# A two-layer hybrid trunk on eight cores: a new order of the opening loads and products, gate products on part of the rows in pairs, more split buffers, and new step lists

## The chip, the cores and the metric

One Trainium2 chip, all 8 cores, one program for each core and no traffic between them. The metric is device time in microseconds of the slowest core. Each core has TensorE (PE), VectorE (DVE), ScalarE (ACT), GpSimd (POOL) and SyncE (SP, which issues nearly all transfers here). Each engine runs its own list of instructions in order, and the lists meet only at semaphores.

## The reference

`DEPTH` is 2: layer 0 is of kind A, layer 1 of kind B. All arrays are float32, SEQ and D_MODEL are 1024.

```python
def _rglru_branch(xr, conv_w, conv_b, gx_w, gx_b, ga_w, ga_b, lam):
    xc = lax.conv_general_dilated(xr, ...) + conv_b            # causal, depthwise, 4 taps
    xb = xc.reshape(B, S, RG_BLOCKS, RG_BLOCK_WIDTH)           # 8 blocks of 96
    gate_x = sigmoid(einsum('bsnh,nhk->bsnk', xb, gx_w) + gx_b)
    gate_a = sigmoid(einsum('bsnh,nhk->bsnk', xb, ga_w) + ga_b)
    log_a = -RG_C * gate_a * softplus(-lam)
    a = exp(log_a)
    b = sqrt(-expm1(2.0 * log_a)) * gate_x * xc
    _, h = lax.associative_scan(combine, (a, b), axis=1)
...
mem_n = _rmsnorm(mem, mem_norm_g)
for layer in range(DEPTH):
    h = _rmsnorm(x, mix_norm_g[layer])
    mkv = mem_n @ w_mem_kv[layer]
    if layer < N_A_LAYERS:
        proj = h @ a_w_in[layer]                               # gate, xr, qm
        y = gelu(gate) * _rglru_branch(xr, ...)
    else:
        kv = _rmsnorm(x, kv_norm_g) @ w_kv_shared
        proj = h @ b_w_in[j]
        y = _sliding_window_attention(qs, shared_k, shared_v, b_sinks[j], pos_bias)
    y_mem = _memory_attention(qm, mk, mv)
    x = x + concatenate([y, y_mem]) @ w_out[layer]
    h = _rmsnorm(x, mlp_norm_g[layer])
    x = x + square(relu(h @ w1[layer])) @ w2[layer]
return _rmsnorm(x, final_norm_g)
```

## The kernel before

Every core owns 128 of the 1024 positions. The recurrence needs all positions before those, so each core computes the recurrent input and its gates (`xr`, `G`) over 1024 positions, and all else on a window of 192 (its own 128 and 64 before). The 768 channels of the recurrence are six tiles of 128 partitions.

**Two parts for each number.** Where precision matters, a value is cut into a rounded high part and the low rest (ACT makes the high part, DVE subtracts), and a product is three TensorE passes, high by high, high by low, low by high (`passes`, L596 to L600). So each 512 KB block of weights, a unit, goes through: a load by SP into a slot, `split_high` on ACT (L1060), `split_low` on DVE (L1382), 24 products on PE. A slot is free for the next unit when its products are done. For the first stretch there are five slots (`ring`); 4 more (`more`, over `HL`) open once the `xr` products are done, and 4 more (`convslots`) after the last gate product. The high parts have four buffers (`wh`).

**Layer 0 up to its output product (phase A).** `STAGES0` is the order on PE, `VECTOR_STEPS0` and `SCALAR_STEPS0` those of DVE and ACT; all three are tables written by hand. `xr j h` is a tile of the recurrent input for a half of the positions, 24 products of 128x512. `mk`, `mv` are the memory's keys and values, `qm` the memory queries, `S`, `T`, `PV` the memory attention. For each tile j: `scale` and `taps` (DVE, the convolution, after ACT's `seed`), `cut` (ACT and DVE, its two parts), `G j` (PE), `gates` and `root` (ACT), `decay` and `scan` (DVE). Then `gate j` (PE, the GeLU branch), `gelu`, `times`, `y`, and `mix_out`, the output product, which takes the tiles of y in the order 6 and 7, 0 to 2, 3, 4, 5.

**The gate products.** The 96-wide blocks don't fall on the 128-wide tiles. Output tile j of three needs the convolution's tiles `GATE_K[j % 3]` = (0, 1), (0, 1, 2), (1, 2); all products use 128 rows, though of the weights only 64 rows of the second tile are not zero in the outer kinds, and only 32 rows of each of the two outer tiles in the middle kind. `gates(j)` (L614 on) makes, for each half and each of the two gates, 2 or 3 times three products of 128x512.

**The opening.** SP loads x tile by tile, mixed with the memory and the first units. `first_stages` (from L610) goes through the eight tiles of x: ACT makes the high part and the square of a tile, DVE the low part and the sum of squares, PE the products of both halves of `xr 0` and, behind them, those of `mk 0` (`MEM_BEHIND`). When the sum of squares is whole, `ns` and `nsb` turn it into the scale of each position; nothing that came from `xr` can be used before that.

**The end of phase A.** Tile 5 goes through the recurrence in halves (`decay 5 h`, `scan 5 h`); `gate_end` multiplies the tiles of y when the last GeLU is there.

## Time and profile before

| | us |
|---|---|
| median of 3 runs | 523.63 |
| lowest, highest | 522.56, 524.52 |
| time of the profiled execution | 524.58 |
| its span (core 5, the slowest; the cores lie between 518.0 and 522.8) | 522.8 |
| busy: PE, PE's weight loads, DVE, ACT | 486.3, 427.1, 422.7, 359.0 |
| granted TensorE clock, mean of the cores | 0.984 to 0.990 |

The profiled execution's time is its span and 1.8 us around it. A row of the timeline gives start, duration, engine, line, what is written and read; rows that follow one another alike are merged into one with a count. A product's duration holds its way through the array, so the spacing of starts, not the duration, is what a product costs in a row of products.

### The profile page before, as it was taken

Reading aid. Unit: us, or ns where it says so; the run is one execution under the profiler, and the core shown is the slowest. Engines: PE = TensorE matmul, PEld = TensorE weight load, DVE = VectorE, ACT = ScalarE, POOL = GpSimd, SP = SyncE. Lnnn points to the kernel's source line nnn. Section 1 sums busy time; section 2 is a strip of 40 time slices with the busy share of each in tenths; the row PEclk is TensorE's granted clock in tenths of the full one; section 3 lists DMA queues with packets and bytes.
Section 4 is the critical chain, followed back from the end, with each engine's and each line's share of the span. In section 5 each row is a group of like instructions: output and inputs, shape, how many; then the busy total and the mean of one; then the engine's idle time right before and its main releaser. Section 6 shows DMA issues by size and latency. Waiting matters only on the chain.

```text
span 522.8 us, 7588 instructions; the slowest of 8 cores (518.0 to 522.8 us)
## 1 busy us (share of the span) xinstructions
PE 486.3 (93%) x2782; PEld 427.1 (82%) x2782; DVE 422.7 (81%) x640; ACT 359.0 (69%) x553; POOL 2.7 (1%) x12
## 2 busy tenths in 40 slices
PE   1789999999999896999999999999999979999994
PEld 0567888788888796999999999999976758888883
DVE  1776678788798988999999967676888789899983
ACT  5772246665788974876766656564897789999772
POOL 0000000000000001000000000000000000000000
PEclk9999999999999978999999999999998999999998
DMA  8942453032664492769777777767994589999951
GB/s 231 263 162 81 132 116 122 0 122 79 203 185 140 158 299 89 229 189 289 237 235 235 224 232 234 227 228 235 265 307 157 169 275 296 327 335 320 323 208 40
DMA packets 39936, 107.17 MB, mean 205 GB/s; under 512 B 3900, under 2 KB 16604, under 8 KB 39900
## 3 DMA queue, kind: packets, MB, share of 16 engines
q1 hardware_dynamic: 37408, 104.79, 63.5%
q10 hardware_dynamic: 2492, 1.90, 2.2%
q8 instruction: 22, 0.36, 0.3%
q14 instruction: 14, 0.11, 0.1%
HBM read 103.99 MB, written 1.11 MB: 201 GB/s over the span
## 4 chain that ended last, share of the span: by engine, by line
PE 84%; DVE 6%; DMA 4%; ACT 2%; issue 2%; SPq 1%; ACTq 0%; DVEq 0%
PE bank L678 21%; PE bank L598 15%; PE bank L599 14%; PE bank L600 14%; PE bank L679 10%; DMA Xp<-xT 4%; PE bank L706 3%; PE bank L661 1%; DVE ringl L1382 1%; PE bank L878 1%; DVE morel L1382 1%; PE bank L790 1%; PE bank L730 1%; SPq L515 1%; ACT wh L1060 1%
## 5 line engine op out<-in xcount | busy, mean ns | idle before, releaser
L1060 ACT ACTIVATE wh<-ring 128x1024 fp32r<-128x1024 f32 (+2 forms) x53 | 53.5, 1020 | 27.4 <-DMA ring<-wst 20.9
L1382 DVE TENSOR_TENSOR ringl<-ring,wh 128x1024 fp32r<-128x1024 f32 (+2 forms) x53 | 62.0, 1180 | 5.9 <-ACT wh L1060 5.1
L598 PE MATMUL bank<-HL,wh 128*128 128x512 f32 (+1 forms) x112 | 44.7, 399 | 15.7 <-DVE ringl L1382 11.5
L1382 DVE TENSOR_TENSOR morel<-more,wh 128x1024 fp32r<-128x1024 f32 (+1 forms) x45 | 53.3, 1209 | 3.2 <-ACT wh L1060 2.4
L1060 ACT ACTIVATE wh<-more 128x1024 fp32r<-128x1024 f32 (+1 forms) x45 | 46.2, 1045 | 8.9 <-PE bank L679 5.8
L678 PE MATMUL bank<-HLw,wh 128*128 128x384 f32 x176 | 50.9, 361 | 0.8 <-DVE CS L1382 0.8
L678 PE MATMUL bank<-hid,wh 128*128 128x384 f32 x176 | 50.5, 359 | 0.0
L600 PE MATMUL bank<-HL,ringl 128*128 128x512 f32 (+1 forms) x112 | 42.3, 378 | 0.0
L599 PE MATMUL bank<-HL,wh 128*128 128x512 f32 (+1 forms) x112 | 42.3, 377 | 0.0
L1068 ACT ACTIVATE half<-bank 128x192 f32<-128x192 f32 x52 | 17.1, 328 | 35.1 <-PE bank L679 33.7
L598 PEld LDWEIGHTS bank<-HL,wh 128*128 128x128 f32 x112 | 21.4, 191 | 22.3 <-issue 12.1
L678 PEld LDWEIGHTS bank<-HLw,wh 128*128 128x128 f32 x176 | 33.0, 188 | 1.0 <-issue 1.0
L678 PEld LDWEIGHTS bank<-hid,wh 128*128 128x128 f32 x176 | 33.0, 188 | 0.0
L1382 DVE TENSOR_TENSOR CS<-convslots,wh 128x1024 fp32r<-128x1024 f32 x26 | 31.5, 1221 | 1.4 <-ACT wh L1060 0.3
L1519 DVE TENSOR_TENSOR mt<-bank,half 128x192 f32<-128x192 f32 x44 | 15.6, 354 | 20.0 <-ACT half L1068 19.8
L1060 ACT ACTIVATE wh<-convslots 128x1024 fp32r<-128x1024 f32 x26 | 27.3, 1052 | 3.6 <-PE bank L679 2.4
L679 PE MATMUL bank<-hid,ringl 128*128 128x192 f32 x112 | 28.1, 251 | 0.0
L1467 DVE SCALAR_TENSOR_TENSOR C<-XR,col,C 128x1024 f32<-128x1024 f32 x18 | 23.1, 1284 | 4.2 <-ACT C L1075 3.7
L679 PE MATMUL bank<-HLw,ringl 128*128 128x192 f32 x104 | 26.0, 250 | 0.0
L600 PEld LDWEIGHTS bank<-HL,ringl 128*128 128x128 f32 x112 | 21.4, 191 | 4.0
L599 PEld LDWEIGHTS bank<-HL,wh 128*128 128x128 f32 x112 | 21.4, 191 | 3.8 <-issue 0.2
L679 PE MATMUL bank<-HLw,CS 128*128 128x192 f32 x96 | 24.1, 251 | 0.0
(356 smaller groups left out, 1415.3 us busy)
## 6 DMA issues: line engine op xcount, KB each, us to landing
ring<-wst SPq DMA_DIRECT2D x79, 512.0 KB, 4.9
more<-wst SPq DMA_DIRECT2D x64, 512.0 KB, 8.1
convslots<-wst SPq DMA_DIRECT2D x41, 512.0 KB, 5.3
Xp<-xT SPq DMA_DIRECT2D x8, 512.0 KB, 13.5
Hw<-HL SPq DMA_DIRECT2D x2, 768.0 KB, 5.4
C<-memT SPq DMA_DIRECT2D x2, 512.0 KB, 14.9
X<-xwin SPq DMA_DIRECT2D x1, 768.0 KB, 6.4
bias<-rep ACTq DMA_DIRECT2D x2, 384.0 KB, 11.9
```

The lines of the kernel that those rows point to most:

```text
L515: sync.dma_start(Xp[:, k, :], xT[:, k, :]).then_inc(x_loaded[k], 16)
L598: T.matmul(out, lh, rh, start=first, stop=False)
L599: T.matmul(out, lh, rl, start=False, stop=False)
L600: return T.matmul(out, ll, rh, start=False, stop=last)
L678: T.matmul(bank_of(g)[:, 0:2 * WIN].rearrange("p (a t) -> p a t", a=2), high(u)[:, ks], pair, start=first, stop=False)
L679: return T.matmul(bank_of(g)[:, 0:WIN], low(u)[:, ks], hi, start=False, stop=last)
L706: ins = T.matmul(bank_of(g)[:, 0:256], memx[:, k, m * P:m * P + P], slot(u)[:, k % 4 * 256:k % 4 * 256 + 256], start=k == 0, stop=k == KT - 1)
L1060: A.activation(high(u)[:, cs], slot(u)[:, cs], ACT.Copy).then_inc(unit_hi, 1)
L1068: A.activation(half[:, n % 2, :], ready(g)[:, WIN:2 * WIN], ACT.Copy).then_inc(half_taken, 1)
L1382: V.tensor_tensor(low(u)[:, cs], slot(u)[:, cs], as32(high(u)[:, cs]), ALU.subtract).then_inc(unit_split, 1)
L1467: ins = V.scalar_tensor_tensor(C[:, j, :], XR[:, tap:tap + S], col[:, tap, j:j + 1], C[:, j, :], ALU.mult, ALU.add)
L1519: empties(g, V.tensor_tensor(dst, bank_of(g)[:, 0:WIN], half[:, HALVED[g] % 2, :], ALU.add))
```

## The change

- **Opening.** The first load is a quarter of unit 0 (the weights for tiles 0 and 1 of x), then tile 0 of x in two halves, tile 1, the rest of unit 0, unit 1 (`xr 1`), tiles 2 to 7, and only then the memory. Tile k of x is now loaded next to where its parts go (`raw(k)`), the last one over `Y`. `first_stages` runs `xr 0` and `xr 1` side by side (`FIRST_PASSES`); `mk 0` comes after `nsb`, and ACT scales the memory in one step after the last tile of x.
- **Gate products.** The full 128-row tile comes as before (`whole`). A product with 64 or 32 rows that count is issued on those rows only (`partial`), those of the two gates one after the other on different rows and into different banks. For the outer kinds the second gate needs the halves of a convolution tile on the other partitions: `swap_halves` copies them by four transfers of 256 KB, before the loads of `xr 4` and of `gate 2` in SP's list. `load_gates` loads a gate unit in three pieces.
- **More buffers** for high parts: four (`wide_g`, over `HL`) from `gate 0` until `w1 8`.
- **ACT** loads the square root's table ahead of the wait for its input (`root_table`).
- **Finer steps at the end.** `gate_end` is cut into the GeLU's last step and `y_times` for each part of y; tile 5 is multiplied straight from the scan's result, without the copy.
- **New tables** for the three engines; in layer 1, `BT 2` on ACT is moved two steps ahead. `toep` moves from `Hq` to `Y`, so the wait for it moves from `cut 2` to the first `PV`.

```diff
-MEM_BEHIND = ((), (), (0, 1), (2,), (3,), (4,), (5,), (6, 7))
+FIRST = 2
+FIRST_PASSES = [(j, k) for j in range(2) for k in range(FIRST)] + [(j, k) for k in range(FIRST, KT) for j in range(2)]
...
-    ('xr', 0, 0), ('xr', 0, 1), ('ns', 0), ('mk', 0, 0), ('mk', 0, 1), ('nsb',), ('xr', 1, 0), ('msum',), ('mk', 1, 0), ('xr', 1, 1), ('qm', 0, 0), ('toep',), ('mv', 0),
...
+    ('xr', 0, 0), ('xr', 0, 1), ('ns', 0), ('xr', 1, 0), ('xr', 1, 1), ('nsb',), ('mk', 0, 0), ('msum',), ('xr', 2, 0), ('xr', 2, 1), ('mk', 0, 1), ('qm', 0, 0),
+    ('mk', 1, 0), ('qm', 0, 1), ('toep',), ('mv', 0), ('S', 0, 0), ('S', 0, 1), ('G', 0), ('xr', 3, 0), ('S', 0, 2), ('S', 0, 3), ('mk', 1, 1), ('xr', 3, 1), ('G', 1),
...
+HIGHS_GATE = 4
...
+               (SPLITN["gate", 0], SPLITN["w1", 8], HIGHS_GATE))
...
+SWAP_BEFORE = [("xr", 4), ("gate", 2)]
...
+            def swap_halves(i):
+
+                sync.wait_ge(conv_split, 2 * (3 * i + 1) + 2)
+                if i:
+                    sync.wait_ge(lru_gated, 4)
+                    sync.wait_ge(bank_done, DONE["G", 2, 1, 1] + 1)
+                for n, (to, of) in enumerate(((slice(64, P), slice(0, 64)), (slice(0, 64), slice(64, P)))):
+                    for part, src in enumerate((conv_high[1], conv_low[1])):
+                        sync.dma_start(as32(swap[i][to, part, :]), as32(src[of, :])).then_inc(swapped[n], 16)
...
+                        for a in range(3):
+                            for which in range(2):
+                                (rows, xh, xl), ns = pieces[which], slice(blocks[which] * P, blocks[which] * P + P)
+                                ins = T.matmul(out[which], (lo if a == 2 else hi)[rows, ns], (xl if a == 1 else xh)[rows, hs],
+                                               start=first and a == 0, stop=last and a == 2)
+                                if a == 2:
+                                    ins.then_inc(bank_done if last else rows_done, 1)
+
+                    if full == 1:
+
+                        top, tail = (slice(0, 32), conv_high[2], conv_low[2]), (slice(96, P), conv_high[0], conv_low[0])
+                        partial((top, tail), (2, 3), True, False)
+                        whole(False, False)
+                        rows_met[0] += 2
+                        pe.wait_ge(rows_done, rows_met[0])
+                        partial((tail, top), (2, 3), False, True)
+                    else:
+
+                        whole(True, False)
+                        pe.wait_ge(swapped[full // 2], 32 * (i + 1))
+                        here, there = (slice(0, 64), slice(64, P)) if full == 0 else (slice(64, P), slice(0, 64))
+                        partial(((here, conv_high[1], conv_low[1]), (there, swap[i][:, 0, :], swap[i][:, 1, :])), (2, 2), False, True)
...
+            def root_table():
+
+                n = primed[0]
+                primed[0] += 1
+                A.activation(unused[:, n:n + 1], gain[:, 0, 0:1], ACT.Sqrt)
...
-                if h != 0:
+                if h != 0 and j < LT - 1:
                     dve.wait_ge(lru_done, count)
                     V.tensor_copy(Y[:, j, :], scanned[:, WINDOW]).then_inc(lru_kept, 1)
...
+                if part[-1] == LT - 1:
+                    dve.wait_ge(lru_done, 2 * LT)
+                    value = scanned[:, WINDOW].unsqueeze(1)
```

**DVE in the opening.** `HL` is the low part of a tile of x, `tmp` the sum of squares, `ringl` the low part of a unit. Before:

```order
L1672 SCALAR_TENSOR_TENSOR HL<-Xp,gain,HL 128x1024
L1382 TENSOR_TENSOR ringl<-ring,wh 128x1024
L1672 SCALAR_TENSOR_TENSOR HL<-Xp,gain,HL 128x1024
L1677 TENSOR_TENSOR tmp<-tmp 128x1024
L1672 SCALAR_TENSOR_TENSOR HL<-Xp,gain,HL 128x1024
L1677 TENSOR_TENSOR tmp<-tmp 128x1024
```

and now:

```order
L1790 TENSOR_TENSOR ringl<-ring,wh 128x256
L1794 SCALAR_TENSOR_TENSOR HL<-Xp,gain,HL 128x512 x2
L1800 SCALAR_TENSOR_TENSOR HL<-Xp,gain,HL 128x1024
L1804 TENSOR_TENSOR ringl<-ring,wh 128x768
L1494 TENSOR_TENSOR ringl<-ring,wh 128x1024
L1810 TENSOR_TENSOR tmp<-tmp 128x1024
L1800 SCALAR_TENSOR_TENSOR HL<-Xp,gain,HL 128x1024
L1810 TENSOR_TENSOR tmp<-tmp 128x1024
```

The low parts of units 0 and 1 now stand among the first tiles; from the third tile on each has its two steps, as before.

**PE at the first gate product.** `CS` holds the high parts of the convolution, `low1` the low part of its tile 1, `swap0` the halves on the other partitions. Before, the first gate of the first half and the start of its second gate:

```order
L598 MATMUL bank2<-CS,wh 128x512
L599 MATMUL bank2<-CS,wh 128x512
L600 MATMUL bank2<-CS,ringl_49 128x512
L598 MATMUL bank2<-CS,wh 128x512
L599 MATMUL bank2<-low1_70,wh 128x512
L600 MATMUL bank2<-CS,ringl_49 128x512
L598 MATMUL bank3<-CS,wh 128x512
L599 MATMUL bank3<-CS,wh 128x512
```

and now the whole of the first half, both gates:

```order
L656 MATMUL bank6<-CS,wh 128x512
L657 MATMUL bank6<-CS,wh 128x512
L658 MATMUL bank6<-CS,ringl_49 128x512
L656 MATMUL bank7<-CS,wh 128x512
L657 MATMUL bank7<-CS,wh 128x512
L658 MATMUL bank7<-CS,ringl_49 128x512
L715 MATMUL bank6<-CS,wh 128x512
L715 MATMUL bank7<-swap0_77,wh 128x512
L715 MATMUL bank6<-low1_75,wh 128x512
L715 MATMUL bank7<-swap0_77,wh 128x512
L715 MATMUL bank6<-CS,ringl_49 128x512
L715 MATMUL bank7<-swap0_77,ringl_49 128x512
```

The first half takes 12 products on 128 rows before; now 6 on 128 rows, then 6 on 64 rows that alternate between bank6 and bank7, with the wait for the swap between them.

**DVE at the end of phase A**, from the second half of tile 5's scan. Before:

```order
L1496 SCALAR_TENSOR_TENSOR tmp_61<-tmp_61 128x512 [waits decay_sqrt,decay_half]
L1499 TENSOR_TENSOR tmp_61<-tmp_61,keepc 128x4 [waits dve_own]
L1501 SCALAR_TENSOR_TENSOR tmp_61<-tmp_61 128x512 [waits lru_gated]
L1504 SCALAR_TENSOR_TENSOR scanned<-tmp_61,scanned 128x512 [waits lru_done,dve_own]
L1507 COPY Y<-scanned 128x192 [waits lru_done]
L1534 SCALAR_TENSOR_TENSOR mt<-mt,bias 128x576 [waits gate_tanh]
L1539 SCALAR_TENSOR_TENSOR Y<-mt,Y 128x192 [waits lru_kept,dve_own]
L1539 SCALAR_TENSOR_TENSOR Y<-mt,Y 128x192 [waits lru_kept] x2
L1544 TENSOR_TENSOR YHL<-Y,YHL 128x192 [waits y_hi] x3
L1382 TENSOR_TENSOR ringl<-ring,wh 128x1024 [waits unit_hi]
```

and now:

```order
L1606 SCALAR_TENSOR_TENSOR tmp_61<-tmp_61 128x512 [waits decay_sqrt,decay_half]
L1609 TENSOR_TENSOR tmp_61<-tmp_61,keepc 128x4 [waits dve_own]
L1611 SCALAR_TENSOR_TENSOR tmp_61<-tmp_61 128x512 [waits lru_gated]
L1614 SCALAR_TENSOR_TENSOR scanned<-tmp_61,scanned 128x512 [waits lru_done,dve_own]
L1657 SCALAR_TENSOR_TENSOR Y<-mt,scanned 128x192 [waits lru_done,gate_ended]
L1662 TENSOR_TENSOR YHL<-Y,YHL 128x192 [waits y_hi] x3
```

The copy is gone, and the GeLU's last step (`mt<-mt,bias`) and two of the three products of y now stand ahead of this half.

## Rows read from the trace of the kernel before

**Rows 1.** The page, 40 slices of the span: busy tenths of PE.

```profile
PE   1789999999999896999999999999999979999994
```

**Rows 2.** Stretches: us, then busy us (instructions) of PE, PEld, DVE, ACT, POOL; clock, DMA share, GB/s.

```profile
41.00:101.90 60.90, 60.90 (x302) 50.45 (x301) 44.00 (x88) 29.60 (x48) 0.00 (x0) 1.00 0.35 97
101.90:157.70 55.80, 55.80 (x290) 46.15 (x289) 46.42 (x50) 38.29 (x49) 0.00 (x0) 1.00 0.47 144
157.70:202.20 44.50, 37.20 (x221) 33.88 (x222) 40.55 (x59) 32.95 (x41) 0.73 (x1) 0.92 0.51 169
202.20:522.80 320.60, 307.91 (x1875) 278.80 (x1873) 268.25 (x423) 231.44 (x384) 0.94 (x2) 0.98 0.77 241
```

**Rows 3.** Timeline, PE: the first two products; the sums for `ns`; `nsb`; `xr 1`'s first.

```profile
11.54 0.77 PE L598 MATMUL bank<-HL,wh 128*128 128x512 f32 x1 [11.54 <-DVE ringl L1382]
12.11 0.63 PE L599 MATMUL bank<-HL,wh 128*128 128x512 f32 x1
...
35.79 1.70 PE L800 MATMUL bank<-means,tmp 128*128 128x1 f32 x14
...
39.55 1.98 PE L815 MATMUL bank<-tmp,ones 128*128 128x512 f32 x4 [0.23 <-DVE tmp L1400]
40.97 0.79 PE L598 MATMUL bank<-HL,wh 128*128 128x512 f32 x1
```

**Rows 4.** Timeline: DVE's low parts for `gate 4`, `gate 5`; PE at `gate 4`, at y's last tile.

```profile
180.61 2.35 DVE L1382 TENSOR_TENSOR morel<-more,wh 128x1024 fp32r<-128x1024 f32 x2
...
181.93 0.50 PE L598 MATMUL bank<-Hw,wh 128*128 128x192 f32 x1 [2.14 <-issue]
182.23 0.42 PE L599 MATMUL bank<-Hw,wh 128*128 128x192 f32 x1
182.44 0.41 PE L600 MATMUL bank<-Hw,morel 128*128 128x192 f32 x1
...
201.70 0.44 PE L678 MATMUL bank<-YHL,wh 128*128 128x384 f32 x1 [4.27 <-DVE YHL L1544]
```

**Rows 5.** Timeline of the opening: ACT on tiles 0, 1, 4, 6 of x, DVE on tile 2.

```profile
6.65 1.15 ACT L1216 ACTIVATE HL<-Xp,gain 128x1024 fp32r<-128x1024 f32 x1 [3.91 <-DMA Xp<-xT]
10.88 1.15 ACT L1216 ACTIVATE HL<-Xp,gain 128x1024 fp32r<-128x1024 f32 x1 [1.19 <-DMA Xp<-xT]
...
15.42 1.28 DVE L1672 SCALAR_TENSOR_TENSOR HL<-Xp,gain,HL 128x1024 fp32r<-128x1024 f32 x1
16.61 1.22 DVE L1677 TENSOR_TENSOR tmp<-tmp 128x1024 f32<-128x1024 f32 x1
...
21.37 1.15 ACT L1216 ACTIVATE HL<-Xp,gain 128x1024 fp32r<-128x1024 f32 x1 [3.21 <-DMA Xp<-xT]
...
28.21 1.15 ACT L1216 ACTIVATE HL<-Xp,gain 128x1024 fp32r<-128x1024 f32 x1 [0.75 <-DMA Xp<-xT]
```

**Rows 6.** Timeline, PE: `mv 0` and the next; second and last product of `G 0`; `S` on 64 rows.

```profile
59.84 7.17 PE L706 MATMUL bank<-ring,memx 128*128 128x256 f32 x32
66.66 0.58 PE L598 MATMUL bank<-HL,wh 128*128 128x512 f32 x1
...
80.66 0.40 PE L599 MATMUL bank<-CS,wh 128*128 128x512 f32 x1
...
85.73 0.39 PE L600 MATMUL bank<-CS,ringl 128*128 128x512 f32 x1
86.06 1.11 PE L730 MATMUL bank<-mk,Qm 64*96 64x256 f32 x8
87.09 0.50 PE L598 MATMUL bank<-HL,wh 128*128 128x512 f32 x1
87.43 0.40 PE L599 MATMUL bank<-HL,wh 128*128 128x512 f32 x1
```

**Rows 7.** Timeline, DVE: the first step of `scan 0`.

```profile
101.90 1.22 DVE L1496 SCALAR_TENSOR_TENSOR tmp<-tmp 128x1024 f32<-128x1024 f32 x1
```

**Rows 8.** The page, DMA issues: KB each, median us from issue to landing.

```profile
Hw<-HL SPq DMA_DIRECT2D x2, 768.0 KB, 5.4
```

269 lines of the change are left out of this document (170 added, 99 removed), and 5 rows, old and new, of tables (SCALAR_STEPS1, STAGES0).

## The prediction

> **What bounds the kernel now.** I read the 40 slices of the page first. PE is busy at nine tenths or more nearly everywhere; the low digits are the first three slices, two about slices 14 to 16, and one near the end [rows 1]. The change lies almost wholly ahead of 202 us, so the next view is the table of stretches. From 41.0 to 157.7 us PE never rests, from 157.7 to 202.2 it is busy 37.2 of 44.5 us and its clock is 0.92; DVE is busy 40.55 there [rows 2]. So two ends of phase A are loose and its middle is full. Then the timeline at each end. In the opening PE's first product starts at 11.54 us and starts follow each other 0.57 us apart at first, and the means of x are summed only at 35.8 us, `nsb` at 39.55; `xr 1` begins at 40.97 [rows 3]. At the end, PE waits 2.14 us for the low part of `gate 4`, which DVE starts only at 180.6, and 4.27 us for y's last tile, which comes from DVE at 201.7 [rows 4]. The opening is set by loads, ACT and DVE, the middle by PE, the end by DVE's list.
>
> **The opening.** Loads first. The first use of x's tile 0 is at 6.65 us; tile 1 is the third block of 512 KB and is used at 10.88, tile 4 the ninth, at 21.37, tile 6 the twelfth, at 28.21, each time right after a wait for the transfer [rows 5]. So a block takes (28.21 - 21.37) / 3 = 2.28 us late and 1.75 us early. In the new list the eight tiles and two units are the first ten blocks, so tile 7 is there at about 21.37 + 2.28 = 23.7 us, and the memory at 28.2. Next DVE: a tile costs it 1.28 us for the low part and 1.22 us for the sum, about 2.45 us in a row [rows 5]. It starts early (a first half tile of 256 KB should be there near 5.9 us, and 0.6 us of ACT and 0.7 us of DVE later PE starts, at about 7.3 us, against 11.54). I put tile 1's low part at 11.8 us, then the rest of unit 0 (0.9), unit 1, which waits for its block and ACT until about 14 (1.2), and the sum (1.2): 16.4 us. Six tiles at 2.45 us give 31.1 us for the last sum and 29.9 us for the last low part. DVE is thus later than the loads, and it bounds the opening. PE needs 12 products for a tile, at 0.23 us 2.8 us: starting tile 2 at 17.7 us it reaches tile 7 at 31.5 us and ends `xr 0` at 32.9. The sums for `ns` take 1.7 us and `nsb` starts 2.1 us after them, as before [rows 3]: 36.7 us, and it ends at 38.1, against 40.97. Also more is done by then: 48 products of `xr 1`, 48 x 0.23 = 11.0 us, in place of 32 passes of `mk 0`, which cost 0.213 us each by (66.66 - 59.84) / 32 [rows 6], 6.8 us. **The opening gives 2.9 + 4.2 = 7.1 us.** If DVE's start slips by 2 us it is 5; if PE's start brings all with it, 9.
>
> **The gate products.** One product of 512 costs (85.73 - 80.66) / 22 = 0.23 us [rows 6]. Of 168, 72 stay whole and 96 become partial, in 48 pairs; if two on different rows run together, 48 x 0.23 = 11.1 us go. Does the trace show such a pair? `S` has two products on rows 0 to 63 and 64 to 127 into two banks, eight passes of 256. From 85.73 to 87.43 is 1.70 us [rows 6]; two products of 512 are in it (0.46), so eight passes take 1.24 us with all that surrounds them. One after the other they would need 8 x 0.213 = 1.70 alone; in four pairs 0.85. So pairs overlap, and going to half rows and back costs 1.24 - 0.85 = 0.39 us. The new code goes there and back 14 times: twice in each of the four outer products, three times in each of the two middle ones. 14 x 0.39 = 5.5 us. **Net, 11.1 - 5.5 = 5.6 us of PE time**, 0.8 of it in `G 0`. I take this value since these rows are the nearest; they show another precision (full fp32 passes) and 64 rows, not 32, so the ends are 11.1 (no cost of changing) and -5.5 (no overlap).
>
> The Trainium skill, TensorEngine Tiling (Array Packing), Key Properties, says that changing the tiling mode drains the engine; the 0.39 us above agrees. The Trainium skill, TensorE: Matmul & The Clock Gate, Part 3, has four row tiles of 32 at 3.07 times the speed of one, not 4; an estimate by that share (0.77) would make the pairs' gain 11.1 - 3.3 before the changes of mode, and the net 2.3 us.
>
> **Swap, loads, buffers, tables.** The swap is 1 MB in four transfers. Its nearest rows are the window copies, 768 KB each inside the core, 5.4 us from issue to landing [rows 8]. By my walk through DVE's list, `cut 1` ends about 6 us before the second product group of `G 0` wants the swap, and `cut 4` about 7 us before that of `G 3`: hidden, by 1 to 2 us. If that cover fails, PE waits 1 to 3 us for each, and behind the waiting SP stand the loads of `xr 4` and of `gate 2`; their slots come free only at about the same time. The extra four buffers let ACT split `gate 3` to `gate 5` ahead; but DVE's low parts come later than ACT's high parts there, so I cost them at nothing. The early table load takes up to 1.3 us out of each of ACT's six square roots, which DVE mostly does not wait for. The moved wait for `toep`, the three-piece gate loads and `BT 2`: nothing, since all lie tens of us, or one short ACT step, off the path; if the loads' cover went, 1 us.
>
> **Phase A put together.** DVE sets its end, so the sum goes over DVE. (1) `scan 0` starts at 101.90 now [rows 7], 15.9 us after `G 0` ends. Up to `G 0`'s end PE has 45.0 us from 40.97; less `xr 1` 11.0, plus `mk 0` 6.8, plus two `S` put ahead 1.4, less 0.8: 41.4 us after 38.1, so 79.5, and `scan 0` starts at about 95.5. (2) From there DVE has 46.42 + 40.55 = 87.0 us of work [rows 2], less about 1.2 (five narrower gate splits, the copy): 85.8. (3) It idles 13.3 of these 100.3 us. Part of that is waiting for PE; PE will be up to 4.8 us sooner, so 8.5 us of idle time stay, and following the new lists hand to hand gives the same. 95.5 + 85.8 + 8.5 = 189.8 us, against 202.2: 12.4 us. I take 11.5, since several units reach PE in this walk with less than 1 us to spare (`xr 4`, `xr 5`, `G 3`, `G 4`, `G 5`), and one, `gate 4`, about 4 us late. PE's stall thus stays at `gate 4`, and what is late next is again y's last tile. Ends: with all 13.3 us idle 7.6; with the 4 us of the last stretch alone, 17. Behind phase A 320.6 us [rows 2] are the same work in the same order.
>
> The profiled execution took 524.58 us, span 522.8 and 1.8 around it, 0.95 above the median. Its successor: 522.8 - 11.5 + 1.8 = 513.1; **at the median, 523.63 - 11.5 = 512.1 us.**
>
> **Rivals.** (a) *The pairs don't overlap.* For: these products are in another format than the pair that the trace shows. Against: that pair. PE then pays 5.5 us more than before for the gates, `G 5` ends only 1 to 2 us sooner than now, and DVE, with less to catch up, ends phase A 2 to 7 us sooner: 519 us. (b) *Nothing comes of it.* The 7.1 us of the opening are lost again, because SP stands in the swap's wait while a slot is free, and ACT and DVE wait for units: within 0.5%, about 522. (c) *Slower, by starving PE.* After the 2.14 us wait at `gate 4` starts follow at 0.21 us for 192 columns instead of 0.11 [rows 4]: the lower of the two clock levels. `gate 4` takes 5.2 us instead of 2.7, and `gate 5` 0.7 too much, so one miss costs 2.1 + 2.5 + 0.7 = 5.3 us. The middle of phase A has none now. With the new lists five units are just in time; if each misses by two us, as a longer run of DVE or ACT than I reckon would do, that is 5 x 5.3 - 11.5 = 15 us slower, some 538; three misses more than forecast turn the sign. Against: DVE has 17 us of idle time between 41.0 and 101.9 [rows 2] to get ahead in. (d) *More*: DVE hardly idles: 505.
>
> **How the numbers follow.** Forecast (507 to 516.5) 0.68, (a) 0.12, (b) 0.08, (c) 0.06, (d) 0.06. Predicted 512.1. The range takes in the forecast's own and (a): 506.5 to 519.5; outside are (b), (c), (d), 0.2. A measurement of this kernel can tell about 0.5%, 2.6 us, from no change. Faster by more: 0.68 + 0.12 + 0.06 = 0.86; within: 0.08; slower: 0.06.
>
> **What would show it.** Opening: PE's first product at 7 to 8 us, `nsb` ending at 38, DVE without a gap from 17 to 31. If `nsb` ends at 36 or before, DVE was not the bound. Pairs: the two partial products of a pair start under 20 ns apart, the next pair 0.22 to 0.23 us later, with 0.1 us more at each change of rows; `G 0` in about 4.9 us, `G 1` in about 6.7. End: PE's wait ahead of y's last tile still names DVE, its first product at about 190; some us of wait at `gate 4`. Wrong would be: waits of PE at L715 for the swap, a clock under 1.00 between 41 and 150 us, or a stretch behind phase A of another length than 320.6 by more than 1.5 us.

## The result, and the profile after

The changed kernel takes **516.62 us** at the median of its executions (514.9 to 517.89), against 523.58 us for the kernel before it; the ratio is **0.987**, 95% interval 0.9851 to 0.9889. That is 7.0 us less; the prediction had 11.5 us less, 512.1 us, with a range of 506.5 to 519.5. Inside that range, the time lies 0.1 us above the 507 to 516.5 that the forecast's own course was given. In part of the executions of most kernels below some cores, mostly two of a die, ran at a granted clock near 0.93 or lower; those are left out, and the table further down says how many are left.

The profiled execution took 514.9 us, span 513.0; it is the shortest of ten. The page of its slowest core, core 1: the 40 slices of PE and of its clock.

```profile
span 513.0 us, 7650 instructions; the slowest of 8 cores (510.2 to 513.0 us)
...
PE   2999999999999759999999999999999979999994
PEclk9999999999999897999999999999999999999998
```

One low digit is left at the start where before there were three [rows 1]. The stretches of core 1, cut at the same events as [rows 2] (end of `nsb`, about `scan 0`, y's last tile):

```profile
8.50:41.96 33.46, 30.79 (x116) 23.40 (x117) 22.75 (x26) 25.86 (x33) 0.00 (x0) 1.00 0.74 231
41.96:102.30 60.34, 60.34 (x309) 48.82 (x309) 48.01 (x92) 29.23 (x51) 0.00 (x0) 1.00 0.42 104
102.30:148.00 45.70, 45.01 (x238) 34.65 (x235) 38.44 (x42) 33.16 (x44) 0.00 (x0) 1.00 0.52 143
148.00:192.90 44.90, 36.48 (x251) 31.19 (x251) 42.43 (x61) 37.44 (x50) 0.73 (x1) 0.94 0.56 189
192.90:513.00 320.10, 307.45 (x1876) 278.76 (x1875) 268.32 (x424) 231.25 (x385) 0.94 (x3) 0.99 0.76 241
```

PE is full in the middle as before, and at the end of phase A DVE is now busy 42.43 of 44.90 us. The last stretch is what it was. Next the opening, PE of core 1 in the timeline:

```profile
8.58 0.77 PE L656 MATMUL bank<-HL,wh 128*128 128x512 f32 x1 [8.58 <-DVE HL L1794]
...
12.84 0.77 PE L656 MATMUL bank<-HL,wh 128*128 128x512 f32 x1 [1.36 <-DVE HL L1800]
...
16.39 0.80 PE L656 MATMUL bank<-HL,wh 128*128 128x512 f32 x1 [0.65 <-DVE ringl L1494]
16.98 0.63 PE L657 MATMUL bank<-HL,wh 128*128 128x512 f32 x1
...
36.23 1.84 PE L886 MATMUL bank<-means,tmp 128*128 128x1 f32 x16
...
40.14 1.99 PE L901 MATMUL bank<-tmp,ones 128*128 128x512 f32 x4 [0.58 <-DVE tmp L1512]
41.96 1.89 PE L745 MATMUL bank<-memx,ring 128*128 128x256 f32 x8
```

PE starts 3 us sooner than in [rows 3], yet `nsb` is later: its last product starts at 41.53 in place of 40.95, and the next stage at 41.96 in place of 40.97. One reason stands in the middle lines: where PE works without a wait, starts follow each other 0.43 us apart (16.98 to the next, 17.41). 512 columns in 0.43 us are 1.2 GHz, the lower of the two levels, and that goes on to 20.4 us, though the granted clock of this stretch is written as 1.00. Core 7 runs the same program. Its timeline:

```profile
8.16 0.77 PE L656 MATMUL bank<-HL,wh 128*128 128x512 f32 x1 [8.16 <-DVE HL L1794]
...
12.43 0.47 PE L656 MATMUL bank<-HL,wh 128*128 128x512 f32 x1 [0.97 <-DVE HL L1800]
12.74 0.39 PE L657 MATMUL bank<-HL,wh 128*128 128x512 f32 x1
...
15.09 0.50 PE L656 MATMUL bank<-HL,wh 128*128 128x512 f32 x1 [1.06 <-DVE ringl L1494]
```

Here the products are 0.23 us apart, the upper level, from 12.4 us on, and the last product of core 7's `nsb` starts at 38.26. Over the eight cores 2 to 16 products of the opening are 0.43 us apart, and the last product of `nsb` starts at 38.26 to 41.53.

The two timelines differ in a second thing. PE waits for the low part of unit 1 (`ringl L1494`), and gets to work on it at 16.39 us on core 1 and at 15.09 on core 7. From there on neither core's PE pauses until it sums. On the five cores that work on unit 1 at the upper level the last product of `nsb` follows 23.1 to 23.2 us behind the first product on unit 1; on the three others it is 23.7, 23.9 and, on core 1, 25.1 us. So of the 3.3 us between the cores 1.3 come from unit 1 and 2.0 from the lower level. On core 1 ACT waited 0.96 us for the transfer of the rest of unit 0, before it came to unit 1; on core 7 not.

DVE's last steps on core 1 come within 0.4 us of the forecast (29.9 for the last low part and 31.1 for the end of the last sum), and then it has nothing to do until PE has summed:

```profile
29.04 1.28 DVE L1800 SCALAR_TENSOR_TENSOR HL<-X,gain,HL 128x1024 fp32r<-128x1024 f32 x1
30.24 1.22 DVE L1810 TENSOR_TENSOR tmp<-tmp 128x1024 f32<-128x1024 f32 x1
38.11 0.17 DVE L1509 TENSOR_SCALAR ncol<-bank 128x8 f32<-128x8 f32 x1 [6.66 <-PE bank L886]
```

So from unit 1 on PE bounds the opening and not DVE. Next one group of pairs of `G 0` between whole products:

```profile
79.39 0.39 PE L658 MATMUL bank<-CS,ringl 128*128 128x512 f32 x1
79.71 0.49 PE L715 MATMUL bank<-CS,wh 64*128 64x512 f32 x1
79.71 0.49 PE L715 MATMUL bank<-swap,wh 64*128 64x512 f32 x1
80.05 0.39 PE L715 MATMUL bank<-low,wh 64*128 64x512 f32 x1
80.05 0.39 PE L715 MATMUL bank<-swap,wh 64*128 64x512 f32 x1
80.28 0.38 PE L715 MATMUL bank<-CS,ringl 64*128 64x512 f32 x1
80.28 0.39 PE L715 MATMUL bank<-swap,ringl 64*128 64x512 f32 x1
80.61 0.50 PE L656 MATMUL bank<-CS,wh 128*128 128x512 f32 x1
```

Two products start together. The second pair follows 0.34 us later and the third 0.23 us after that: inside a group a pair costs what one product cost. A change of rows costs 0.1 us at the change and 0.1 us at the start behind it (79.39 to 79.71 to 80.05, and 80.28 to 80.61 to 80.94), so going to half rows and back costs 0.4. `G 0` takes 4.95 us from its first product to the next stage's, where the forecast was 4.9, and `G 1` 6.54, forecast 6.7. On some cores the swap is late; core 2 shows the longest wait of this execution (PE), behind it the step before `scan 0`'s scan and the end of phase A on core 1 (DVE, then PE):

```profile
78.78 0.49 PE L715 MATMUL bank<-CS,wh 64*128 64x512 f32 x1 [1.83 <-DMA swap<-low]
```

```profile
97.07 1.22 DVE L1606 SCALAR_TENSOR_TENSOR tmp<-tmp 128x1024 f32<-128x1024 f32 x1
...
99.73 2.29 DVE L1614 TENSOR_TENSOR_SCAN scanned<-tmp 128x1024 f32<-128x1024 f32 x1
...
172.87 1.22 DVE L1494 TENSOR_TENSOR morel<-more,wide_g 128x1024 fp32r<-128x1024 f32 x1
```

```profile
174.19 0.40 PE L656 MATMUL bank<-Hw,wide_g 128*128 128x192 f32 x1 [3.21 <-issue]
...
192.44 0.69 PE L762 MATMUL bank<-YHL,wh 128*128 128x384 f32 x1 [4.16 <-DVE YHL L1662]
```

These answer to [rows 7] and [rows 4]: `scan 0`'s first step at 97.07 in place of 101.90, y's last tile at 192.44 in place of 201.70, and the two waits of PE at the end still there, the first at `gate 4`, the second for DVE.

Since each core of an execution runs the opening and the swap a little differently, I read each profile on all its cores and cut it at three events: the start of `nsb`'s last product (N), the start of `scan 0`'s scan instruction (S; 99.73 above), and PE's first product on y's last tile (Y). The table has the mean over the eight cores. "Time" is the median of the executions that count, with their number; the ratio is to the kernel before as it ran alongside (medians of 522.9 to 523.9), so small differences are better read from the ratios.

| kernel | time, us | ratio to before | N | N to S | S to Y | Y to end |
|---|---|---|---|---|---|---|
| before | 523.58 | 1 | 40.12 | 63.62 | 96.08 | 320.86 |
| changed | 516.62 | 0.987 | 39.37 | 58.46 | 93.01 | 320.76 |
| e1 extra products | 516.24 (3) | 0.9855 | 39.71 | 58.81 | 93.21 | 320.94 |
| e2 order turned | 517.29 (6) | 0.987 | 40.14 | 58.32 | 94.18 | 320.92 |
| e3 gates whole | 520.06 (5) | 0.9922 | 40.65 | 58.32 | 97.00 | 320.44 |
| e4 more on DVE | 518.37 (5) | 0.9896 | 40.88 | 58.56 | 95.30 | 320.57 |
| e5 same rows | 522.30 (2) | none | 39.59 | 59.56 | 99.23 | 320.58 |
| e6 no swap | 515.78 (4) | 0.9858 | 40.44 | 58.37 | 93.15 | 320.80 |
| e7 PV first | 516.19 (3) | 0.9863 | 39.92 | 58.48 | 93.42 | 320.96 |
| e8 combination | 514.45 (3) | 0.9832 | 37.95 | 58.48 | 93.53 | 320.94 |
| e9 gate 4 first | 516.35 (3) | 0.9879 | 40.10 | 58.35 | 93.83 | 320.38 |
| e10 grouped (6 cores) | none | none | 39.54 | 58.61 | 92.40 | 320.91 |
| e11 all (1) | 515.41 (1) | none | 38.20 | 58.60 | 94.69 | 320.87 |
| e12 rest off (4 cores) | 519.43 (1) | none | 39.29 | 59.64 | 92.95 | 321.97 |

By the two profiles the mean core gains 0.75 + 5.16 + 3.07 + 0.10 = 9.1 us. Over all executions it gains 6.8 (519.64 to 512.88), and the slowest core as much (521.53 to 514.83): the profiled execution of the changed kernel is 1.3 below the average of its kind (511.59 against 512.88) and that of the kernel before 1.0 above (520.68 against 519.64).

### The profile page after: what moved, and what is told of

Same layout as the page of the kernel before. It is cut to its first block, busy times and chain, and to the rows that moved or that the text cites. A ratio compares the mean times of both kernels' runs of the same rounds, so it can differ in the third digit from the quotient of the medians.

```text
span 513.0 us, 7650 instructions; the slowest of 8 cores (510.2 to 513.0 us)
## 1 busy us (share of the span) xinstructions
PE 480.1 (94%) x2782; PEld 416.8 (81%) x2782; DVE 421.1 (82%) x641; ACT 359.9 (70%) x565; POOL 2.7 (1%) x12
## 4 chain that ended last, share of the span: by engine, by line
PE 78%; DVE 11%; ACT 4%; DMA 3%; issue 2%; SPq 1%; ACTq 0%; DVEq 0%
PE bank L762 22%; PE bank L656 12%; PE bank L658 11%; PE bank L657 11%; PE bank L763 10%; PE bank L745 3%; DVE ringl L1494 2%; PE bank L715 2%; DMA ring<-wst 2%; DMA swap<-low 2%; DVE morel L1494 2%; PE bank L792 1%; PE bank L964 1%; PE bank L876 1%; DVE scanned L1614 1%
## 5 line engine op out<-in xcount | busy, mean ns | idle before, releaser
L1149 ACT ACTIVATE wh<-ring 128x1024 fp32r<-128x1024 f32 (+2 forms) x51 | 50.3, 1005 | 16.7 <-DMA ring<-wst 10.3
L1494 DVE TENSOR_TENSOR ringl<-ring,wh 128x1024 fp32r<-128x1024 f32 (+2 forms) x51 | 58.3, 1160 | 3.4 <-ACT wh L1149 2.5
L762 PE MATMUL bank<-HLw,wh 128*128 128x384 f32 x192 | 55.4, 360 | 0.7 <-DVE CS L1494 0.7
L656 PE MATMUL bank<-HL,wh 128*128 128x512 f32 (+1 forms) x112 | 45.2, 404 | 10.6 <-DVE HL L1794 8.6
L762 PE MATMUL bank<-hid,wh 128*128 128x384 f32 x168 | 48.2, 359 | 0.0
L1494 DVE TENSOR_TENSOR morel<-more,wh 128x1024 fp32r<-128x1024 f32 x36 | 43.5, 1221 | 3.0 <-ACT wh L1149 1.9
L657 PE MATMUL bank<-HL,wh 128*128 128x512 f32 (+1 forms) x112 | 43.5, 388 | 0.0
L1149 ACT ACTIVATE wh<-more 128x1024 fp32r<-128x1024 f32 x36 | 37.8, 1056 | 3.6 <-PE bank L658 2.5
L762 PEld LDWEIGHTS bank<-HLw,wh 128*128 128x128 f32 x192 | 36.0, 188 | 1.3 <-issue 1.3
L656 PEld LDWEIGHTS bank<-HL,wh 128*128 128x128 f32 x112 | 22.1, 197 | 17.1 <-issue 11.7
L1494 DVE TENSOR_TENSOR CS<-convslots,wh 128x1024 fp32r<-128x1024 f32 x27 | 32.6, 1221 | 1.5 <-ACT wh L1149 0.8
L762 PEld LDWEIGHTS bank<-hid,wh 128*128 128x128 f32 x168 | 31.5, 188 | 0.0
L1579 DVE SCALAR_TENSOR_TENSOR C<-XR,col,C 128x1024 f32<-128x1024 f32 x18 | 23.1, 1283 | 3.5 <-ACT C L1173 3.1
L657 PEld LDWEIGHTS bank<-HL,wh 128*128 128x128 f32 x112 | 22.3, 199 | 3.7
```

What stands on the lines that cost most here:

```text
L656: T.matmul(out, lh, rh, start=first, stop=False)
L657: T.matmul(out, lh, rl, start=False, stop=False)
L762: T.matmul(bank_of(g)[:, 0:2 * WIN].rearrange("p (a t) -> p a t", a=2), high(u)[:, ks], pair, start=first, stop=False)
L1149: A.activation(high(u)[:, cs], slot(u)[:, cs], ACT.Copy).then_inc(unit_hi, 1)
L1494: V.tensor_tensor(low(u)[:, cs], slot(u)[:, cs], as32(high(u)[:, cs]), ALU.subtract).then_inc(unit_split, 1)
L1579: ins = V.scalar_tensor_tensor(C[:, j, :], XR[:, tap:tap + S], col[:, tap, j:j + 1], C[:, j, :], ALU.mult, ALU.add)
```

## The experiments

**e1: keep PE at work in the opening.** Theory: PE's lower level cost the opening what was forecast as gain.

```diff
+WARM = (20, 10, 10)
...
+            def warm(n):
+                for _ in range(n):
+                    T.matmul(bank[BANKS - 1][:, 0:P], ones[:, :], ident[:, :], start=True, stop=True)
...
                 for j, k in FIRST_PASSES:
+                    if (j, k) == (0, 1):
+                        warm(WARM[1])
+                    if (j, k) == (1, 0):
+                        warm(WARM[2])
...
+            warm(WARM[0])
             first_stages()
```

> The changed kernel with 40 products of 128 columns in full fp32 (ones by ident, into a bank that nobody reads yet) where TensorE waits in the opening: 20 ahead of its first product, 10 ahead of tile 1, 10 ahead of unit 1. In the changed kernel TensorE works from 8.58 to about 20.8 us at the lower clock level (starts 0.43 us apart), and that is what my theory says the opening lost. By it, products of 512 columns then follow each other 0.23 us apart from the start or soon after it; the 12 products of tiles 0 and 1 of xr 1 end near 19.3 in place of 21.9, the sums for ns start near 34.3 in place of 36.23, nsb ends 2 to 2.5 us sooner (near 39.2), and the time falls by 1 to 2.5 us. The rival, that loads, ScalarE and VectorE set the opening whatever TensorE's clock is: the sums for ns start within 0.3 us of 36.2, and the time is the same within 0.5 us. A miss would be that the extra products last longer than the waits they fill: then tile 0 starts later than 8.6 us, and the time grows by up to 2 us.

The timeline of PE, core 1 (each such product has two records):

```profile
1.94 7.58 PE L672 MATMUL bank<-ident,ones 128*128 128x128 f32 x40 [1.94 <-POOL ident L622]
9.28 0.47 PE L657 MATMUL bank<-HL,wh 128*128 128x512 f32 x1
...
14.74 2.39 PE L672 MATMUL bank<-ident,ones 128*128 128x128 f32 x20
16.89 0.47 PE L657 MATMUL bank<-HL,wh 128*128 128x512 f32 x1
...
34.70 1.84 PE L895 MATMUL bank<-means,tmp 128*128 128x1 f32 x16
```

The kernel's own products run 0.23 us apart from the first one, on all eight cores, and N lies at 39.39 to 40.00 everywhere, where the changed kernel has 38.26 to 41.53. From the first product on unit 1 to the end of the opening all cores now take the same time as the fast cores did, so the lower level was what the others lost, and on core 1 1.5 us are regained. But the small spread has a second cause: the last ten extra products hold every core back from unit 1, by 0.1 to 0.7 us, until 16.3 to 16.9 us, and that hides that unit 1 itself is there at different times (15.7 to 16.8). This costs 0.4 us on the mean core, so the mean did not come down. And `G 0` waits for the swap on six cores, up to 1.5 us. Of the 1 to 2.5 us expected nothing is seen in the time: it is not told apart from the changed kernel's (0.9855, 0.9818 to 0.9893).

**e2: turn the order of a group.** Three products of one bank, then three of the other.

```diff
-                        for a in range(3):
-                            for which in range(2):
+                        for which in range(2):
+                            for a in range(3):
```

> The changed kernel with the same products, but in each group of partial products the three of one bank first, then the three of the other, so that only the third of one can stand beside the first of the other. If products on different rows run together (my theory), a group of six then needs five product times in place of three: 16 groups x 2 x 0.22 = 7.0 us more of TensorE time, G 0 takes 4.95 + 4 x ... worked by its two groups, 4.95 + 0.9 = 5.8 us, and G 1, with four groups, 6.5 + 1.8 = 8.3 us. Of this the part ahead of scan 0 is 2.6 us, and from there VectorE's list bounds, with some waits for TensorE in it: the time grows by 3 to 6 us. The rival, that pairs do not overlap and the gate products lost nothing by being cut: G 0 and G 1 stay at 4.95 and 6.5 us and the time stays.

The theory missed. The rival's numbers came (`G 0`, `G 1` and the time stay), but not its reason. The timeline of a group in `G 0`:

```profile
81.09 0.50 PE L715 MATMUL bank<-CS,wh 64*128 64x512 f32 x1
81.10 0.50 PE L715 MATMUL bank<-swap,wh 64*128 64x512 f32 x1
81.43 0.39 PE L715 MATMUL bank<-low,wh 64*128 64x512 f32 x1
81.44 0.39 PE L715 MATMUL bank<-swap,wh 64*128 64x512 f32 x1
```

The pairs are there all the same: the fourth product in program order starts 10 ns behind the first. Products on other rows don't wait for those listed ahead of them, at least three products deep. So this run did not price the overlap. It showed something else, on cores 1, 3 and 7, PE in `G 3`:

```profile
143.92 0.79 PE L715 MATMUL bank<-CS,wh 64*128 64x512 f32 x1 [2.14 <-DMA swap<-low]
143.93 0.79 PE L715 MATMUL bank<-swap,wh 64*128 64x512 f32 x1
144.51 0.62 PE L715 MATMUL bank<-low,wh 64*128 64x512 f32 x1
```

The swap is 2.1 to 2.4 us late, and the products behind it are at the lower level (0.43 us apart until 147 us on core 1): `G 3` takes 8.7 us on cores 1 and 3 and 7.45 on core 7, in place of 5.0 to 5.3, and these three cores end at 516.2 to 517.1, the others at 510.9 to 513.4.

**e3: gate products whole again**, with before's `gates`, one load for a unit, no swap, and without ACT's wait for `G 2` ahead of the seed of tile 4 (which guards the swap's memory; e6 leaves it out too); all else of the change kept.

```diff
-        return (4 if unit[1] % 3 == 1 else 3) * P
+        return 2 * len(GATE_K[unit[1] % 3]) * P
...
-    return 3 if unit[0] == "G" else 1
+    return 1
...
-                if UNITS[u] in SWAP_BEFORE:
-                    swap_halves(SWAP_BEFORE.index(UNITS[u]))
```

> The changed kernel with the gate products whole, as before the change (168 products on all 128 rows, no swapped copies, one load a unit), and all other parts of the change kept. My theory puts the pairing at 5.6 us of TensorE time, 0.8 of it in G 0 and the like in each outer product, 1.2 in each middle one: G 0 takes 5.5 to 5.8 us, G 1 7.6 to 8.3 us. TensorE is never idle from 42 to 148 us, so scan 0 comes about 1 us later for G 0 and G 1 is 1 us longer, and the time grows by 2 to 4.5 us. If VectorE's list alone sets phase A behind scan 0, it grows by 0.8 to 1.5 us only. The rival that the changes of rows and the swap eat the gain: no difference, or up to 1 us less than the changed kernel.

`G 0` to `G 5` take 5.65, 8.35, 5.56, 5.75, 8.45 and 5.61 us, 39.4 together; in the changed kernel, where no swap is late, 4.95, 6.54, 4.85, 4.98, 6.55 and 4.93, 32.8. The pairing saves 6.6 us of PE inside these stages; 0.1 us each falls on the neighbours, behind five of them and ahead of `G 1`, which leaves 6.0. The time is 0.9922 (0.9898 to 0.9946) of before's, 0.0052 x 523.6 = 2.7 us more than the changed kernel, inside what was expected. That is the pairing less what its swap costs; against e6, which has the pairs and no swap, it is 0.0064 x 523.6 = 3.4 us. N to S stays: the 0.7 us of `G 0` are worth nothing there. The worth stands in S to Y, 97.00 against 93.01: `G 1` to `G 5` are 5.9 us longer, and 4.0 of them come through.

**e4: more work on DVE.**

```diff
+                for _ in range(4 if n == 0 else 0):
+                    link(V.tensor_tensor(YHL[:, ks, 1, :], Y[:, ks, :], as32(YHL[:, ks, 0, :]), ALU.subtract))
```

> The changed kernel with VectorE's low part of y's first two tiles done five times in place of once (same values, each waits for the one before): 4 x 0.55 = 2.2 us more of VectorE, at about 155 us. My theory is that VectorE's list is what ends phase A: y's last tile comes 2.0 to 2.4 us later and the time grows by as much. If TensorE (3.37 us of wait ahead of gate 4) or ScalarE set it, the 2.2 us are hidden in part: under 1 us.

S to Y grows by 2.3 us in the one profile, all that was added; the time by 1.4 to 1.8 (0.9896, 0.9873 to 0.9918, against 0.987; 518.37 against 516.62), and the mean core over all executions by 1.3 (514.2 against 512.9). Expected were 2.0 to 2.4, the rival had under 1, and the measured time lies between. Most of the added work comes through, so DVE's list is what mostly ends phase A; that a part is hidden isn't ruled out.

**e5: both products of a pair on the same rows.**

```diff
-                        partial((top, tail), (2, 3), True, False)
+                        partial((top, top), (2, 3), True, False)
...
-                        partial((tail, top), (2, 3), False, True)
+                        partial((tail, tail), (2, 3), False, True)
...
-                        partial(((here, conv_high[1], conv_low[1]), (there, swap[i][:, 0, :], swap[i][:, 1, :])), (2, 2), False, True)
+                        partial(((here, conv_high[1], conv_low[1]), (here, conv_high[1], conv_low[1])), (2, 2), False, True)
```

> The changed kernel with both partial products of each pair on the same rows (the second one multiplies the rows of the first again, so the gate values are wrong; the number of products, their sizes, banks, loads, copies and waits are the same). The run with the order of a group's products turned round kept G 0 at 4.95 us, so what makes them run together is not their order but, by my theory, that they stand on different rows. Then here each pair costs two product times: G 0 4.95 + 6 x 0.23 = 6.3 us, G 1 6.54 + 12 x 0.23 = 9.3 us, the two together with G 2 to G 5 48 x 0.23 = 11.0 us more of TensorE; scan 0 comes 4.1 us later, and the time grows by 6 to 10 us. The rival, that narrower products are cheaper by themselves (fewer rows, less to do) and that nothing overlaps: G 0 and G 1 stay and the time stays.

Timeline of PE, core 4, one group (two products in a line now):

```profile
78.02 0.73 PE L715 MATMUL bank<-CS,wh 64*128 64x512 f32 x2
78.58 0.63 PE L715 MATMUL bank<-low,wh 64*128 64x512 f32 x2
79.05 0.62 PE L715 MATMUL bank<-CS,ringl 64*128 64x512 f32 x2
```

Two products now need 0.47 us. `G 0` takes 6.35 us where the swap is in time, 1.40 more for its six pairs, as reckoned. `G 1` takes 8.50, only 1.96 more for twelve: there a group on the last rows is followed by one on the first, and these again run together. The time is 522.3 (two executions), 5.7 us more than the changed kernel, just under the expected 6 to 10. The rival falls: a product on fewer rows is not cheaper by itself, all the gain is overlap.

**e6: no swap.**

```diff
-                if UNITS[u] in SWAP_BEFORE:
-                    swap_halves(SWAP_BEFORE.index(UNITS[u]))
...
-                        pe.wait_ge(swapped[full // 2], 32 * (i + 1))
...
-                        partial(((here, conv_high[1], conv_low[1]), (there, swap[i][:, 0, :], swap[i][:, 1, :])), (2, 2), False, True)
+                        partial(((here, conv_high[1], conv_low[1]), (there, conv_high[1], conv_low[1])), (2, 2), False, True)
```

> The changed kernel without the eight transfers of the swap and without the waits for them; the products that read the swapped copies read the unswapped tile on the same rows in its place (gate values wrong, same rows, sizes and pairs). In the trace of the run with turned order, cores 1, 3 and 7 wait 2.3 us for the swap ahead of G 3's first pair and then run at the lower clock level through G 3; these cores end at 516.2 to 517.1 us and the others at 510.9 to 513.4. My theory: the swap's cover in G 3 is too thin, and costs on some cores and executions 3 us; without it all cores pass G 3 in 4.9 us, and the median falls by 0.5 to 2 us. The rival that the swap is covered and the 516 us come from elsewhere: the same within 0.5 us.

`G 0` takes 4.95 to 4.97 us and `G 3` 4.94 to 4.95 on all cores; the changed kernel had up to 6.86 and 5.72. All four executions lie at 515.70 to 515.93, the changed kernel's at 514.9 to 517.89: none of the four is one of the long executions. At the median it is 0.8 us less, but the intervals overlap (0.9858, 0.983 to 0.9886, against 0.9851 to 0.9889), and the mean core is no faster (512.7 against 512.9, and 512.5 for e7, which has the swap and ran alongside). So what the swap costs in time is between nothing and some 2 us, and is not shown closer.

**e7: PV 0 to PV 2 ahead of G 3**, so that the swap gets 1 us more.

```diff
-    ('xr', 4, 0), ('G', 2), ('xr', 4, 1), ('T', 0, 0), ('mv', 1), ('T', 0, 1), ('xr', 5, 0), ('xr', 5, 1), ('T', 0, 2), ('T', 0, 3), ('G', 3), ('PV', 0, 0),
-    ('PV', 0, 1), ('PV', 0, 2), ('gate', 0), ('PV', 0, 3), ('G', 4), ('gate', 1), ('gate', 2), ('G', 5), ('gate', 3), ('gate', 4), ('gate', 5),
+    ('xr', 4, 0), ('G', 2), ('xr', 4, 1), ('T', 0, 0), ('mv', 1), ('T', 0, 1), ('xr', 5, 0), ('xr', 5, 1), ('T', 0, 2), ('T', 0, 3), ('PV', 0, 0),
+    ('PV', 0, 1), ('PV', 0, 2), ('G', 3), ('gate', 0), ('PV', 0, 3), ('G', 4), ('gate', 1), ('gate', 2), ('G', 5), ('gate', 3), ('gate', 4), ('gate', 5),
```

> The changed kernel with PV 0, PV 1 and PV 2 of the memory attention ahead of G 3 in TensorE's list in place of behind it: same work, and the swap gets 1.0 us more of cover. By my theory the wait at G 3's first pair, 0.3 to 0.5 us on most cores and 2.3 on a few, shrinks by 0.9 us and no core falls to the lower clock level there; the time falls by 0.3 to 1.5 us. The rival: G 3 itself is waited for by VectorE (decay 3) and comes 1.0 us later, so that the end moves back by up to 1 us or stays.

`G 3` takes 4.96 to 4.98 us on six cores, 5.16 and 5.89 on the others, so the waits there do go on most. S to Y doesn't fall (93.42 against 93.01), and the time (0.9863, 0.983 to 0.9896) is not told apart from the changed kernel's.

**e8: a combination**: e1 with fewer extra products, the sums for `ns` ahead of `xr 0`'s last tile, and e7.

```diff
+WARM = (14, 8, 6)
...
+                    if (j, k) == (0, KT - 1):
+                        norm_means(NS_PREFIX)
                     u, ks = UNIT["xr", j], slice(k * P, k * P + P)
...
-                    if (j, k) == (0, KT - 1):
-                        norm_means(NS_PREFIX)
```

> Meant to be faster than both kernels: the changed kernel with 28 extra products in the waits of the opening (14 ahead of the first product, 8 ahead of tile 1, 6 ahead of unit 1: 12 fewer than in the first such run, whose last ones ran 0.5 us into unit 1's time), the sums for ns ahead of xr 0's last tile in place of behind it, and PV 0 to PV 2 ahead of G 3. With TensorE at full rate from its first product the 96 products of the opening have no wait behind unit 1 (16.4 us), the sums for ns start near 33.1 in place of 34.7 to 36.2, nsb finds its input ready and ends near 38.6 on every core (38.3 to 41.5 in the changed kernel), with mk 0 begun behind it. The slowest core then ends 2 to 3 us sooner than in the changed kernel: ratio about 0.982. If loads and VectorE bound the opening, nsb ends as before and the time stays within 0.5 us.

N lies at 37.13 to 38.68, on average 1.4 us ahead of the changed kernel's profile, and `nsb` waits for nothing. PE starts on unit 1 at 14.9 to 16.4 us, and the 1.5 us left between the cores are this. The ratio is 0.9832 (0.9798 to 0.9866), 2.0 us less than the changed kernel; the three executions took 513.67, 514.45 and 515.2. It is the fastest version with a time here, but the intervals overlap; the mean core over the executions is at 511.1 us, against 512.5 in e7, which ran alongside.

**e9: the low part of gate 4 ahead of scan 4.**

```diff
-    ('split', ('gate', 3)), ('scan', 4), ('split', ('gate', 4)), ('decay', 5, 0), ('gelu', 0), ('split', ('wout', 0, 0)), ('split', ('wout', 0, 1)), ('gate', 3),
+    ('split', ('gate', 3)), ('split', ('gate', 4)), ('scan', 4), ('decay', 5, 0), ('gelu', 0), ('split', ('wout', 0, 0)), ('split', ('wout', 0, 1)), ('gate', 3),
```

> The changed kernel with VectorE's low part of gate 4 ahead of scan 4 in place of behind it. TensorE then has gate 4 about 2.6 us sooner, its wait of 3.37 us ahead of gate 4 (on every core of the changed kernel) shrinks to about 1 us, and it should stay at the upper clock level through gate 4 and gate 5. My theory: on half of the cores the products behind that wait cost VectorE nothing, since VectorE's own list ends phase A, and there nothing is won; on the other cores (2, 0 in the changed kernel's trace) the lower clock level lasts some 1.3 us longer, VectorE waits for gate 4 and gate 5, and these lose 1.0 to 1.5 us. So the slowest core gains 0 to 1.3 us, and the median falls by 0 to 1.0 us. The rival that TensorE's wait itself is on the path: 2 to 3 us faster. Slower by up to 1 us if scan 4, and with it y's tile 4, is what the end waits for.

The wait at `gate 4` is gone and comes back one stage on, at `gate 5` (PE, core 1):

```profile
177.71 0.33 PE L656 MATMUL bank<-Hw,wide_g 128*128 128x192 f32 x1 [4.01 <-issue]
```

S to Y is 93.83, no shorter, and the time 0.9879 (0.9852 to 0.9905): the same. I had looked at one wait and not at the unit behind it. As I read it, what PE waits for here is DVE's list as a whole.

**e10: the halves of a gate product grouped by rows.**

```diff
-                        whole(True, False)
-                        pe.wait_ge(swapped[full // 2], 32 * (i + 1))
...
+                    for h in range(2):
+                        whole(h, True, False)
+                    pe.wait_ge(swapped[full // 2], 32 * (i + 1))
...
+                    for h in range(2):
+                        partial(h, ((here, conv_high[1], conv_low[1]), (there, swap[i][:, 0, :], swap[i][:, 1, :])), (2, 2), False, True)
```

> The changed kernel with the gate products of both column halves grouped by their rows: both halves whole, then both in pairs (outer gates), or both in pairs, both whole, both in pairs (middle gates). Same products; TensorE goes to half rows and back 1 time in place of 2 in an outer gate product and 2 times in place of 4 in a middle one, and the swap gets 1.4 us more of cover. By the 0.39 us for a change to half rows and back, G 0 takes 4.95 - 0.4 = 4.55 us, G 1 6.54 - 0.8 = 5.75 us, all six 3.2 us less; the waits for the swap in G 0 (0.2 to 2.0 us) and G 3 (0.4 to 0.9) go on nearly all cores. The time falls by 2 to 3.5 us: ratio 0.981 to 0.983. The rival that a change of rows costs nothing and what I took for it is the start of any product behind a semaphore: G 0 and G 1 keep their lengths, and only the swap's waits go, 0.5 us.

`G 0` takes 4.53 us, `G 1` about 6.13, `G 2` 4.45, `G 3` 4.53 (5.67 on one core). One trip to half rows less costs 0.40 to 0.42 us less, in the middle gates too, where the expectation had miscounted: they made three trips, as the prediction says, and make two now. The rival, a product's start behind a semaphore, doesn't explain the 0.4 us: with the same waits at the next bank and the next half, but no change of rows, e3's products stay 0.23 us apart. The edit also makes the first product wait for both halves of `cut`. No execution of this kernel counts, so there is no time. On the six cores of its profile that do, `G 0` waits for the swap on one only and S to Y is 92.40, 0.6 less than in the changed kernel, for some 2 us less of PE. Such six cores of each of its eight executions have a mean span of 511.4 us, against 512.9 both in the changed kernel and in e9, which ran alongside: 1.5 less, where 2 to 3.5 were expected.

**e11: e8 with e9 and e10.**

```diff
+WARM = (14, 8, 6)
...
-    ('split', ('gate', 3)), ('scan', 4), ('split', ('gate', 4)), ('decay', 5, 0), ('gelu', 0), ('split', ('wout', 0, 0)), ('split', ('wout', 0, 1)), ('gate', 3),
+    ('split', ('gate', 3)), ('split', ('gate', 4)), ('scan', 4), ('decay', 5, 0), ('gelu', 0), ('split', ('wout', 0, 0)), ('split', ('wout', 0, 1)), ('gate', 3),
```

> Meant to be the fastest: the earlier combination (28 extra products in the opening's waits, the sums for ns ahead of xr 0's last tile, PV 0 to PV 2 ahead of G 3; ratio 0.9832) with the gate products grouped by rows and the low part of gate 4 ahead of scan 4. If the gains are on TensorE and add up, 2 to 4 us less than that: ratio 0.976 to 0.980. If VectorE's list is by now the bound from scan 0 on, a sooner TensorE is worth little: 0.981 to 0.983.

Missed: one execution, 515.41, and S to Y is 94.69, longer than in any part alone except e4 and the slower gates. The gains on PE don't add: over all executions the cores that count have a mean of 511.8 us, e8's 511.1. On all eight cores PE now waits 1.2 us ahead of `G 4`, for a bank that DVE has not emptied. On five of them `G 4` then takes 6.1 to 6.2 us; on cores 0, 5 and 7 PE falls to the lower level inside it, and it takes 9.22, 7.68 and 9.25. On core 0:

```profile
146.55 0.51 PE L725 MATMUL bank<-CS,wh 32*128 32x512 f32 x2 [1.21 <-DVE Y L1701]
...
149.35 0.63 PE L658 MATMUL bank<-low,wh 128*128 128x512 f32 x1
149.78 0.63 PE L659 MATMUL bank<-CS,ringl 128*128 128x512 f32 x1
```

**e12: early table loads and the four buffers off.**

```diff
-                A.activation(unused[:, n:n + 1], gain[:, 0, 0:1], ACT.Sqrt)
+                pass
...
-               (SPLITN["gate", 0], SPLITN["w1", 8], HIGHS_GATE))
```

> The changed kernel without the early table loads (a square root then loads its own table when it comes) and without the four extra buffers for ScalarE's high parts of gate 3 to gate 5 and wout. I costed both at nothing. By that: the same within 0.5 us. The rival: ScalarE is busy 9.8 of 10 us from 150 to 180 us, and waits of its square roots of 1.3 us each, or of its high parts for a free buffer, stand on the path of decay 3 to decay 5: 1 to 3 us slower.

Only one execution counts, 519.43, but the cores of all seven that count have a mean span of 514.3 us, 1.5 more than the changed kernel's and e9's, which ran alongside, and the four of the profile show where: N to S is 59.64, where the changed kernel has 58.2 when the swap is in time, 1.4 us more. ACT ahead of `scan 0`, first here (core 2), then in the changed kernel (core 1):

```profile
89.33 1.28 ACT L1212 ACT_TABLE_LOAD   x1 [2.21 <-DVE tmp L1596]
90.62 1.06 ACT L1212 ACTIVATE tmp<-tmp 128x1024 f32<-128x1024 f32 x1
```

```profile
89.85 1.28 ACT L1156 ACT_TABLE_LOAD   x1
...
92.06 1.06 ACT L1213 ACTIVATE tmp<-tmp 128x1024 f32<-128x1024 f32 x1 [0.71 <-DVE tmp L1597]
```

The 1.28 us of the table load stand on the way to `scan 0` without the change and beside DVE's work with it; the four buffers open only at `gate 0`, behind `scan 0`. S to Y is 92.95, as in the changed kernel, so the later loads and the buffers together are worth nothing there. The 1.2 us more behind Y I put down to the edit itself, which also takes out the load ahead of the last square root, which the kernel before has too.

## Why the prediction was right, and where it was wrong

It named faster, the time lies in its range, and most of the mechanism came as forecast. But the gain is 7.0 us for 11.5, and the time is inside the range only because that took in rival (a), whose course did not come; that it lies 4.5 us above the forecast and not more is in part luck, since an error in one term was made up by an error in another. Step by step:

**"The opening gives 2.9 + 4.2 = 7.1 us": the 2.9 failed.** N was to be about 38.1 and is 39.37 on the mean core and 41.53 on the slowest; before, 40.12 and 40.95. So the term is 0.75 us on the mean core and a loss of 0.6 on the slowest. Seven more profiles with the same opening (e2 to e7 and e9) have N at 39.6 to 40.9, 40.25 on average, against 40.12 in the one profile of before: nothing gained.

Two things in the working were wrong. The first is unit 1. The prediction has its low part done at 15.2 us (14, and 1.2 of DVE), and with tile 2 at 17.7 it has PE on it at 14.9. It is done at 15.0 to 16.5 us, and PE starts on it at 15.8 on average, 16.0 in the seven other profiles. From there PE has work without a pause, so all of this lateness reaches N, about 1 us. The second is "PE needs 12 products for a tile, at 0.23 us". The 12 products on unit 1 behind that wait take 2.8 to 2.9 us at the upper level, and 3.3 on average in the changed kernel's profile and 3.7 to 4.4 in the seven others: 0.4 and some 1.1 us more. [Rows 3] had the sign of it, "0.57 us apart at first". I took it as the old opening's matter and did not carry it over to one that starts PE sooner and leaves it waiting twice. That "DVE bounds" was wrong by the prediction's own numbers: it has DVE's last low part at 29.9 us and PE at tile 7 only at 31.5. The rest of the walk, from tile 2 to N, came to 0.1 us.

That the level costs what is said is shown by e1, where no core loses anything behind unit 1; with fewer extra products and the sums moved up N comes to 37.95 (e8). Why unit 1 is late is read from the traces only (loads that come later on some cores); no run changed the loads. Nor does a run have the old opening, so what the new one is worth in time is not shown: e3 and e12 account for 2.7 and some 1.5 of the 7.0 us, and what is left, some 3, holds the finer steps at the end too. The 4.2, more work done by then, came in: from N to the end of `G 0` 41.6 us were measured on core 1, and 41.4 forecast.

**The gate pairs: right.** They overlap (e5), a change of rows and back costs 0.40 to 0.42 us where `S` had given 0.39 (e10), and net 6.0 us of PE are saved where 5.6 were forecast (e3). The 14 changes had been charged in full; but behind `G 3` and ahead of `G 4`, beside `PV`, the whole products of e3 pay for a change too, so less of it is new. The Trainium skill, TensorEngine Tiling (Array Packing), Key Properties, says that changing the tiling mode drains the engine; the 0.40 us of e10 agree. The Trainium skill, TensorE: Matmul & The Clock Gate, Part 3, gave 2.3 us by an estimate from four row tiles; here two row tiles lose nothing, 0.23 us for a pair. In time the pairing is worth 2.7 us with its swap.

**The swap: hidden on most cores, not on all.** "Hidden, by 1 to 2 us" was too near to nothing: waits of up to 1.8 us in `G 0`, 0.3 to 0.7 in `G 3` on six cores, and in one execution of e2 2.1 to 2.4 us on three cores with the lower level behind it. Such waits were named as a sign of being wrong, and it came. Both terms were too good. The cover in `G 0` is 4.5 us from the first issue to the pair's turn, not 6. And the 5.4 us from issue to landing scatter: on core 2, with its wait of 1.8 us, the four transfers are issued from 72.3 to 74.2 us and land 5.1 to 7.3 us later; on core 1, with no wait in `G 0`, they take 3.1 to 5.3. The price in case the cover fails, 1 to 3 us for each, was right for the waits; for the time e6 gives 0.8 us at the median, inside the noise.

**Table loads at nothing: wrong, to the good.** They save 1.4 us ahead of `scan 0` (e12). That is most of the 2.0 us by which `scan 0` follows `G 0` sooner than forecast: (97.07 - 83.08) = 14.0 us, forecast 95.5 - 79.5 = 16.0. This paid back half of what the opening lost on the profiled core, and it is the luck named above. The buffers and the later loads are worth nothing, as said.

**DVE ends phase A: right in the main.** From `scan 0`'s first step to y's last tile core 1 takes 192.44 - 97.07 = 95.4 us; the forecast, with 11.5 taken, gives 95.2. Most of 2.2 us more on DVE comes through (e4), and to move PE's wait wins nothing (e9). But it holds in one direction only: 5.9 us more of PE behind S cost 4.0 (e3), and some 2 us less gave 0.6 (e10). With the change the two are nearly in balance there. Behind phase A 513.0 - 192.44 = 320.6 us, as forecast.

**The sum.** On the profiled core: opening 3.4 us later (41.53 for 38.1), 1.9 regained up to `scan 0`, 0.2 lost behind it: span 513.0 for 511.3. To the median it adds what no term held: I had set the median 0.95 under the profile, as before, and it lies 1.7 above it. 1.7 + 1.7 + 1.0 = 4.4 of the 4.5 us. Since the time is that of the slowest of eight cores, each chance wait, the level and unit 1 in the opening, the swap in `G 0` and `G 3`, counts with its longest.

**The rivals.** (a) fell by the pairs' timeline, though its 519 us are nearer to the measured 516.6 than the forecast's 512.1. (b) had about 522, and the opening's gain did not vanish whole. (c), starving PE, did occur, on single cores: in e2 a late swap took `G 3` from 5.0 to 8.7 us, in e11 `G 4` from 6.15 to 9.2. The changed kernel is near this edge, and in e11 PE sooner goes over it. (d), 505, did not come.

## What to carry to other kernels

Where an engine starts sooner, take its rate from its own first products and not from its middle, and count what it waits for in between: products that follow a wait may cost twice, and the last input that it waits for sets all that follows it without a pause. When a run narrows a spread, ask whether it took the cause away or only held all cores back to the latest (e1 did both). With eight cores the time is the worst core's, so a transfer that is hidden by 1 us on average is not hidden; read a profile on all cores before calling a stage bound. And when one engine is moved ahead, ask for each later stage which unit or bank it meets next: e9 moved a wait by one stage, e11 made a new one.

## What the runs showed of the hardware

Products on different rows need not be listed in turn: three on one half and then three on the other run as pairs (e2, 81.09 and 81.10 us), and groups of neighbouring calls overlap where their rows differ (e5, `G 1` 8.50 us for an expected 9.3). One and the same program had 2 products at the lower clock level in the opening on one core and 16 on another. And PE waits of about the same length had different ends: 1.8 us in `G 0` on core 2 of the changed kernel were followed by products 0.23 us apart, 2.1 us in `G 3` of e2 by products 0.43 us apart, and the same 1.2 us ahead of `G 4` in e11 by the upper level throughout on five cores and by 0.43 us within a microsecond or so on three. What decides between these stays open here.
